# The expert table u copied from DRAM to DRAM, during the mixers, into the order of the expert pass

## The diff under test

Before, each half of a pair is loaded by four DMAs of 128 KB in pieces of 1 KB (256 floats of one expert's row). Now a scratch tensor in DRAM holds u in the order in which the pass reads it; a half of a pair is one DMA of 512 KB with 8 KB for each of 64 partitions. The scratch tensor is filled for each layer by 128 DMAs from DRAM to DRAM of 512 KB in 1 KB pieces, issued by SyncE: between the weight loads of the input projection, in the mixers, and in the start of PEER. Each covers 16 pairs; the load of the first pair of each 16 waits for the 32 copies of that range.

```diff
 # input projection, even layer: after the loads of each weight block
+        s.relay.lay(sp, 2)
...
+MLSTM_LAID, CHUNKS_LAID, HGRN_LAID = 20, 54, 6
...
 # mlstm_prompt, sync
+            s.relay.lay(sp, MLSTM_LAID)
             sp.wait_ge(s.ml_carried.sem, s.ml_carried.at(TT))
...
 # rwkv_chunks
+        @block.sync
+        def _(sp):
+            s.relay.lay(sp, CHUNKS_LAID)
...
-        dve.wait_ge(q.u_loaded[slot].sem, q.u_loaded[slot].at(128 * (pair // 2 + 1)))
+        dve.wait_ge(q.u_loaded[slot].sem, q.u_loaded[slot].at(32 * (pair // 2 + 1)))
...
+RANGES, RANGE = 4, 16
+class Relay:
+    def __init__(self, s):
+        self.s, self.layer, self.next = s, 0, 0
+        self.laid, self.full = s.peer.hid_loaded, []
+        self.pairs = s.nc.dram_tensor("u_by_pairs", [NK // TJ, P, 4, TJ, 256], F32).ap()
+
+    def lay(self, sp, count):
+        s = self.s
+        if not self.next:
+            self.full = [sem.at(16 * 32) for sem in self.laid]
+        src = s.io["peer_u"][self.layer].rearrange("(b p a j) (c f) -> a c p b j f", b=4, p=32, j=TJ, c=4)
+        dst = self.pairs.rearrange("a (c p) b j f -> a c p b j f", c=4)
+        for _ in range(count):
+            part, rest = self.next // 32, self.next % 32
+            c, b, j = rest // (4 * TJ), rest // TJ % 4, rest % TJ
+            these = slice(RANGE * part, RANGE * part + RANGE)
+            sp.dma_start(dst[these, c, :, b, j, :], src[these, c, :, b, j, :]).then_inc(self.laid[part].sem, 16)
+            self.next += 1
+
+    def wait(self, eng, pair):
+        part = pair // RANGE
+        eng.wait_ge(self.laid[part].sem, self.full[part])
...
 def load_u(s, q, eng, layer, pair, half):
-    u_dram = s.io["peer_u"][layer].rearrange("(b p a j) (c f) -> a c p b j f", b=4, p=32, j=TJ, c=4)
-    slot = pair % 2
-    for j in range(TJ):
-        for c in (2 * half, 2 * half + 1):
-            eng.dma_start(q.u[32 * c:32 * c + 32, slot, :, j, :], u_dram[pair, c][:, :, j]).then_inc(
-                q.u_loaded[slot].sem, 16)
+    slot, rows = pair % 2, slice(64 * half, 64 * half + 64)
+    if pair % RANGE == 0:
+        s.relay.wait(eng, pair)
+    eng.dma_start(q.u[rows, slot].rearrange("p b j f -> p (b j f)"),
+                  s.relay.pairs[pair].rearrange("p b j f -> p (b j f)")[rows]).then_inc(q.u_loaded[slot].sem, 16)
...
 # peer_start, sync, for each k of 16
+                if k > 3:
+                    s.relay.lay(sp, (32 * RANGES - s.relay.next) // (HC - k))
...
 # input projection, odd layer, after each weight block from the third on
+            s.relay.lay(sp, 3)
...
 # HGRN, sync, after each load of a modulation block
+                s.relay.lay(sp, HGRN_LAID)
...
 # before the head norm of the even layer
+        s.relay.lay(sp, 10)
```

More of the change, by code:

```diff
@@ L2424, in low_u, with close @@
                               ALU.subtract).then_inc(q.u_ready.sem, 1)
-def load_u(s, q, eng, layer, pair, half):
-    u_dram = s.io["peer_u"][layer].rearrange("(b p a j) (c f) -> a c p b j f", b=4, p=32, j=TJ, c=4)
-    slot = pair % 2
-    for j in range(TJ):
-        for c in (2 * half, 2 * half + 1):
-            eng.dma_start(q.u[32 * c:32 * c + 32, slot, :, j, :], u_dram[pair, c][:, :, j]).then_inc(
-                q.u_loaded[slot].sem, 16)
+RANGES, RANGE = 4, 16
[19 more added lines that the diff above has]
+        eng.wait_ge(self.laid[part].sem, self.full[part])
+    def close(self):
+        assert self.next == 32 * RANGES
+        for sem in self.laid:
+            sem.close(16 * 32)
+        self.layer, self.next = self.layer + 1, 0
+def load_u(s, q, eng, layer, pair, half):
+    slot, rows = pair % 2, slice(64 * half, 64 * half + 64)
[3 more added lines that the diff above has]
+                  s.relay.pairs[pair].rearrange("p b j f -> p (b j f)")[rows]).then_inc(q.u_loaded[slot].sem, 16)
 def high_q(s, q, act, i):
@@ L2745, in peer_hidden @@
     eq4 = lambda ap: ap.rearrange("p h (k a) -> p h k a", a=TOPK)
+    s.relay.close()
     gbuf = q.gbuf.rearrange("p (o a j t) -> p o a j t", o=2, t=GT, j=GJ)
@@ L3265, in peer_hidden @@
         q.ss_stored[i].close(32)
-        q.u_loaded[i].close(128 * NK // TJ // 2)
+        q.u_loaded[i].close(32 * NK // TJ // 2)
         q.hid_stored[i].close(16 * NK // 2)
@@ L3672, in ahead, with laid @@
             o.mods.load(sp, i)
-    split_stage(s, s.proj, groups, True, ahead, cleared, dve_later=masked, scaled_here=True)
+    def laid(sp, b):
+        if b >= 2:
+            s.relay.lay(sp, 3)
+    split_stage(s, s.proj, groups, True, ahead, cleared, dve_later=masked, scaled_here=True, sp_each=laid)
     s.block_made.close(len(LEVELS) - 1)
@@ L4336, in build @@
         q.hid_loaded = [Signal(s, f"hid_loaded{i}") for i in range(4)]
+        s.relay = Relay(s)
         even_layer(s, Buffers(s.bufs.arena))
```

## The program it belongs to

```python
s = einsum('thcd,hckd->thck', q, keys)            # q = x @ w_q
s_top, i_top = top_k(s, 16)
cand = s_top[:, :, 0, :, None] + s_top[:, :, 1, None, :]
best, pos = top_k(cand.reshape(n, 8, 256), 16)
gate = softmax(best)                              # experts: the indices of pos
u = take(u_tab, experts)
act = gelu(einsum('thkd,td->thk', u, x))
out = einsum('thkd,thk->td', take(v_tab, experts), gate * act)
```

## Baseline

| | |
|---|---|
| median of 3 runs | 3923.66 us |
| the profiled execution | 3931.1 us, span 3929.2 us |
| granted TensorE clock, mean | 0.958 |
| PE, VectorE, ScalarE, GpSimd busy | 92%, 73%, 40%, 35% of the span |
| mixer and start of PEER, layer 0 and 1 | about 0 to 740 us, 2060 to 2650 us |
| pass over u, layer 0 and 1 | about 740 to 1380 us, 2650 to 3330 us |
| pass over v, layer 0 and 1 | about 1380 to 2060 us, and from 3330 us |
| DMA moved in all | 921.56 MB in 616319 packets |

### Profiler output for the unedited kernel

The page is one execution under the profiler, slowest core; times in us unless marked ns, Lnnn a source line. Parts: engine busy times, 40 slices in busy tenths (PEclk is TensorE's granted clock), DMA queues, the critical chain, the costliest instruction groups (busy, mean ns, idle before and its releaser), DMA issues. The chain is left out here.

```text
span 3929.2 us, 67836 instructions
## 1 busy us (share of the span) xinstructions
PE 3602.2 (92%) x26536; PEld 3447.4 (88%) x26536; DVE 2876.0 (73%) x5547; ACT 1578.0 (40%) x2912; POOL 1392.2 (35%) x873
## 2 busy tenths in 40 slices
PE   7996889989997999999999978998999899899998
PEld 7984778988997899999989956898899889899998
DVE  6455655899986646888964388589998765688886
ACT  4221323335664533333333254323556454333333
POOL 0000001366656654333520000135666565433331
PEclk9998899999998999999999979999999899999999
DMA  7521135279999988999963242527899999899995
GB/s 224 181 70 49 48 110 100 61 218 274 295 267 327 323 275 297 386 360 378 361 229 97 76 117 72 109 64 208 278 298 268 330 323 288 300 385 377 386 374 199
DMA packets 616319, 921.56 MB, mean 235 GB/s; under 512 B 68057, under 2 KB 516178, under 8 KB 595522
## 3 DMA queue, kind: packets, MB, share of 16 engines
q1 hardware_dynamic: 460948, 564.03, 45.3%
q0 software_dynamic: 78336, 285.25, 20.2%
q10 hardware_dynamic: 76718, 67.96, 6.2%
HBM read 801.10 MB, written 111.56 MB: 232 GB/s over the span
## 5 line engine op out<-in xcount | busy, mean ns | idle before, releaser
L3081 PE MATMUL ps<-h_parts,u_parts 128*128 128x384 f32 x6144 | 1151.9, 345 | 55.9 <-POOL u_parts L2423 28.7
L3081 PEld LDWEIGHTS ps<-h_parts,u_parts 128*128 128x128 f32 x6144 | 1096.6, 194 | 64.7 <-POOL u_parts L2423 40.9
L2423 POOL TENSOR_TENSOR u_parts<-u_turned,u_parts 128x1024 fp32r<-128x1024 f32 x256 | 613.4, 2397 | 526.7 <-ACT u_parts L2418 524.8
L3529 PE MATMUL ps<-w_parts,v_parts 128*128 128x384 f32 x4080 | 729.6, 336 | 13.7 <-DVE w_parts L3321 13.7
L3529 PEld LDWEIGHTS ps<-w_parts,v_parts 128*128 128x128 f32 x4080 | 711.8, 189 | 15.0 <-DVE v_parts L3298 14.8
L3330 POOL DMA_INDIRECT row_places<-in_peer_v_dram,row_index x256 | 392.7, 1534 | 615.3 <-DVE row_sums L3344 573.0
L2418 ACT CAST u_parts<-u_turned 128x1024 fp32r<-128x1024 f32 x256 | 269.2, 1051 | 353.4 <-DVE u_turned L2410 353.1
L2410 DVE STREAM_TRANSPOSE u_turned<-u_rows 128x1024 f32<-128x1024 f32 x256 | 317.2, 1239 | 101.4 <-POOL u_parts L2423 61.7
L3529 PE MATMUL ps<-first_w,first_v 128*128 128x384 f32 x2064 | 373.4, 335 | 6.7 <-PEq L2982 6.1
L3529 PEld LDWEIGHTS ps<-first_w,first_v 128*128 128x128 f32 x2064 | 360.4, 188 | 7.6 <-issue 6.7
L3344 DVE SCALAR_TENSOR_TENSOR row_sums<-row_places,row_hidden,row_sums 128x1024 f32<-128x1024 f32 x252 | 322.0, 1278 | 15.8 <-DMA row_places<-in_peer_v_dram,row_index 14.5
(11 more groups left out here) (680 smaller groups left out, 5660.3 us busy)
## 6 DMA issues: line engine op xcount, KB each, us to landing
u_rows<-in_peer_v_dram SPq DMA_DIRECT2D x86, 1024.0 KB, 11.4
u_rows<-in_peer_u_dram ACTq DMA_DIRECT2D x512, 128.0 KB
u_rows<-in_peer_u_dram SPq DMA_DIRECT2D x512, 128.0 KB
hidden_tiles<-hidden SPq DMA_DIRECT2D x256, 192.0 KB, 5.3
gate_matrices<-h SPq DMA_DIRECT2D x48, 1024.0 KB, 10.5
gates<-gate_matrices SPq DMA_DIRECT2D x32, 1536.0 KB, 10.6
u_turned<-hidden_tiles SPq DMA_DIRECT2D x256, 192.0 KB, 8.8
v_rows<-in_peer_v_dram SPq DMA_DIRECT2D x42, 1024.0 KB, 10.7
```

What stands on the lines that cost most here:

```text
L2423: s.nc.gpsimd.tensor_tensor(q.uTs[:, (n + 1) % 3, 1], q.uT[:, n % 2], q.uTs[:, (n + 1) % 3, 0].bitcast(F32), ALU.subtract).then_inc(q.u_re ...
L3081: ins = mm(ps[:, n % 2, 0:TD], q.uTs[:, (n + 1) % 3, wp, k, :], q.hs[:, xp, k, 0:TD], start=k == 0 and (wp, xp) == (0, 0), stop=k == DT - ...
L3529: ins = nc.tensor.matmul(ps[:, o, 0:TD], q.vs[n % 3][:, vp, o * P:(o + 1) * P], q.ws[n % 3][:, wp, 0:TD], start=n == 0 and (vp, wp) == (0, ...
```

## Forecast, written ahead of the run

The prediction took the pass over u as not purely bound by PE, with late gathered rows holding VectorE and then PE. It summed 2 x (25 - 8) = 34 us saved, so 3890 us, range 3835 to 3950.

## On the chip

Slower: a run takes 3.0% more time than it did.

The kernel became slower: 4049.95 us (median of 4 runs, 4038.69 to 4052.47) against 3923.33 us before, a ratio of 1.0303 with a 95% interval of 1.028 to 1.0326. That is 127 us more, where 34 us less had been forecast. The profiled execution of the changed kernel has a span of 4048.3 us, 119.1 us more than before.

The account below looks back on a forecast made before the run.

Parts of the forecast that it names:

- fewer packets would let these rows land sooner: Passes over u: 8 KB in place of 1 KB pieces land gathered rows sooner, returning 25 us of PE's idle time a layer.
- The chain that the prediction gave: Pass over u: a late row holds VectorE, then the transposed unit (ScalarE waits 165.7 us for it), then GpSimd and PE.
- the 53.0 us: First pass over u: VectorE's wait for gathered rows alone, beside 505 us busy in that stretch.
- a smaller gain: Pass over u: 25 us a layer, not all 64 idle, since gathers stay and their queue shares engines with longer pieces.
- slow case: Copies beside chunk products cost double, outlast 140 us, hold loads; 8 KB pieces delay gathers: 3965 us; chance of slower 0.28.
- put their cost to the stage at nothing: Chunk products, DMA share 0.02: copies placed there mostly fit, with no cost to this stage in the sum.
- The price of the copies: Copies, each layer: 62 ns a packet, so 65536 pieces cost 254 us of all 16 engines; 27648 beside chunk products, 107 us.
- ScalarE's saved issues: Pass over u: three of four u issues go from ScalarE's and SyncE's queues; ScalarE's alone worth little, as it has idle time.
- The 8 us a layer for weights behind copies in the same queue: Weight loads standing behind copies in the same queue: a cost of 8 us a layer.

## Review

### Why the prediction was wrong

The loads of 8 KB pieces made the two passes over u 79.0 us longer, and the copies made the chunk products (the small matmuls of RWKV-7 in layer 0) 40.7 us longer; the span of the profiled execution grew by 119.1 us. The prediction had a gain in the first place and no cost in the second.

**Main cause, first part: the pass over u (+79.0 of 119.1 us).** GpSimd gathers rows of u by indirect DMA for VectorE while the pass loads u. The prediction said that fewer packets would let these rows land sooner and give back 25 us a layer, a size that no row of the trace gave. This step failed with its sign. VectorE's waits for gathered rows rose from 198.1 to 275.1 us over both layers (+77.0), and the passes from 1460.6 to 1539.6 us (+79.0). In layer 0 VectorE's work (561.9 us before, 559.9 after) and its other waits (66.2 and 67.2 us) stayed, and with the waits for rows they fill the pass but for 5 us, so every us of later rows became a us of the pass. The chain that the prediction gave, from a late row over VectorE to the transposed unit and ScalarE, held, and carried a loss: ScalarE's wait for transposed units rose from 176.4 to 270.7 us. The median landing of the gathers in layer 0 went from 7.7 to 8.3 us, the longest from 13.2 to 15.3. With each half of a pair loaded straight from u in 8 KB pieces and no copies at all the passes still took 72.0 us more than before; with the same single loads in 1 KB pieces, 26.4 us more. The size of the pieces, with the order of reading that changed with it, is thus shown as the larger part (45.6 us of the 72.0).

The prediction also read its rows too low: the 53.0 us that it took for all waits for gathered rows are one of three groups, which make 79.0 us in its stretch of 710 to 1350 us and 102.3 us in the whole pass, which ends at 1498 us and not at 1380.

The prediction had named the reason, that the gathers' queue shares the engines with longer pieces, but entered it only as a smaller gain and in its slow case. The Trainium skill's page "DMA: Bandwidth & Descriptors" (section "Queues, rings and completion order") has each DMA engine take turns between its queues, a whole packet of one before it goes to the next. What the runs show fits that: the waits for 4 KB rows grew with the pieces of the other queues (276.5 us against 217.1). In that section of the Trainium skill a packet is a group of descriptors. The profile counts each piece as a packet (the 3968 pieces of 8 KB and 992 small packets on ScalarE's queue in the pass of layer 0 make its 4960); neither the turns nor their unit is seen here.

**Counting packets was the wrong measure.** ScalarE's queue carries half of the loads of u. Its row (packets, MB, share of the 16 engines) in the pass of layer 0, before, after, with single loads straight from u in 8 KB pieces, and with the same in 1 KB pieces:

```profile
q10 hardware_dynamic: 35712, 32.52, 15.6%
q10 hardware_dynamic: 4960, 32.51, 18.3%
q10 hardware_dynamic: 4960, 32.51, 18.2%
q10 hardware_dynamic: 32736, 32.51, 19.5%
```

The packets fell from 35712 to 4960, while the time of the engines rose from 15.6% of 735 us (115 us) to 18.3% of 773 us (141 us) for the same 32.5 MB. In loads that are otherwise alike the larger pieces bought little: 18.2% of 757 us (138 us) against 19.5% of 745 us (145 us) in 1 KB pieces. The rise over before came with the rest of the loads' form, one issue for each half of a pair and one stretch of 1 MB.

**Main cause, second part: the chunk products (+41 us).** The prediction put 54 copies beside these products because the DMA share was 0.02 there, and put their cost to the stage at nothing. This step failed too. The price of the copies held: their 27648 pieces were issued within 92 us and cost 56 ns a packet (104.9% of 16 x 90 us over 26749), against 62 ns forecast. They did not outlast the stage or hold up the loads behind it, as the slow case had it. But by that price they fill the engines for 107 us, and the stage had 104.1 us from its first to its last product, not the 140 that the slow case gave it. What was missed is that an idle DMA share is not the absence of a need: TensorE runs some 1600 matmuls in 50 us here, each with a weight load, and its own instructions come through the same engines. The queues from 424 to 514 us, first before, then after:

```profile
q8 instruction: 22, 0.36, 1.7%
```

```profile
q1 hardware_dynamic: 26749, 26.56, 104.9%
q8 instruction: 12, 0.20, 0.9%
```

In the same 90 us 12 blocks of instructions of 16 KB arrive in place of 22, and 1648 matmuls run in place of 2838; over the whole stage it is 26 blocks in both, for 3311 matmuls and 3313 weight loads, 255 instructions a block. A block takes 1.1 us of an engine before and after. Which waits for which is told by the order of events. The stalls of PE in the changed kernel have no releasing engine ("issue", in brackets the idle time before the row):

```profile
433.54 2.29 PE L1926 MATMUL ps<-arena 64*64 64x64 f32 x39 [3.06 <-issue]
...
440.10 2.25 PE L1926 MATMUL ps<-arena 64*64 64x64 f32 x57 [0.52 <-issue]
...
445.74 0.50 PE L1926 MATMUL ps<-arena 64*64 64x64 f32 x9 [1.32 <-issue]
...
454.57 2.63 PE L1926 MATMUL ps<-arena 64*64 64x64 f32 x43 [4.50 <-issue]
```

Blocks begin to arrive at 431.1, 437.6, 443.3 and 452.1 us, 2.4 to 2.5 us before these four matmuls. All eleven stalls without a releaser of 0.5 us or more in the stage end 2.4 to 2.8 us after the start of a block, and from one such end to the next TensorE starts 256 matmuls and weight loads, once 512. The windows between the first three ends (PE and PEld are the first two counts):

```profile
433.50:440.05 6.55, 6.05 (x128) 5.91 (x127) 2.12 (x5) 1.12 (x3) 0.00 (x0) 0.56 1.06 308
440.05:445.70 5.65, 4.18 (x127) 3.93 (x127) 1.69 (x4) 1.49 (x4) 0.00 (x0) 1.00 1.08 320
```

So TensorE used up one block after the other and stood until the next had come: the stalls are waits for its instructions. They are also not the whole price. The stage as a whole, before and after:

```profile
425.60:529.70 104.10, 98.72 (x3311) 95.15 (x3313) 59.66 (x157) 29.38 (x66) 0.00 (x0) 1.00 0.02 4
426.00:570.80 144.80, 112.11 (x3311) 107.50 (x3313) 59.97 (x157) 29.38 (x66) 0.00 (x0) 0.89 0.68 191
```

For the same 3311 matmuls the waits without a releaser went from 0.3 to 27.6 us, and PE was busy 13.4 us longer at a mean granted clock of 0.89 in place of 1.00; the two make the 40.7 us. In two runs with nothing changed in TensorE's work, the products took 128.0 us with copies in bursts of 1.5 MB and 107.0 us with copies spread out at the same mean rate. That fits a block of instructions standing behind a long row of pieces; that it is held up in the engines' queues is inferred from this, not read from a row. In the input projection, which runs only some 450 matmuls in 50 us, the DMA share rose from 0.55 to 0.79 (100 to 150 us) with no cost. The Trainium skill's page "Runtime: NRT & Kernel Launch" (section "Instruction fetch mechanics") says that instructions come in blocks of 16 KiB, 256 instructions each, over a DMA queue of their own, and calls the cost of crossing from one to the next "mostly hidden". The trace agrees on the size (0.36 MB in 22 packets, 256 instructions between stalls); hidden the cost is here before the change (0.3 us), and not under a DMA share of 1.05 (27.6 us).

**The smaller terms.** No gain from ScalarE's saved issues can be seen, which had been put at little. The 8 us a layer for weights behind copies in the same queue were too much: outside the two passes and the chunk products the kernel differs by less than 1 us in sum.

**What stays open.** With one load for each half of a pair, straight from u and in 1 KB pieces, the passes took 744.6 and 742.4 us and are still 26.4 us over before: VectorE waits 19.0 us more for gathered rows and 22.3 us more for the loads of its own units, and spends some 15 us less on the rest. Whether that comes of one issue in place of four or of reading one stretch of 1 MB stays open. Runs with the old loads scatter from 722 to 739 us for a pass, so some of it may be scatter, but both of these passes lie above that. Why a block of instructions starts late is, as said, inferred.

### What to carry to other kernels

Before a stage with idle DMA engines is filled, look at how many instructions it runs: TensorE, with a matmul and a weight load every 30 ns here, needed a block of 16 KB from those engines every 4 us, and bulk copies belong there only in small portions, so that few pieces stand queued (107.0 us for the stage against 128.0 at the same mean rate). Where an engine is full with work plus waits for small gathers, judge a change of the bulk loads by when the gathers land, and not by the number of packets; longer pieces in another queue delayed them here at the same bytes. A wait of such an engine moved the stage one for one.

### What the runs showed of the hardware

Copies from DRAM to DRAM in 1 KB pieces ran at about 300 GB/s (read), 56 ns a packet, no dearer than the mean packet of before (62 ns). Loads of u in 8 KB pieces took 138 us of all engines for ScalarE's half in one pass, the same loads in 1 KB pieces 145 us, and the loads of before, four issues of 128 KB in 1 KB pieces, 115 us.

A stall was paid twice on TensorE. With half of the copies beside the chunk products, issued in nine groups, TensorE stood idle from 438 to 440.7 us; then the granted clock fell to half (0.50, the level of 1.2 GHz) and the matmuls of 1 us to 24, before full speed came back with 41. The rows are windows of 1 us for PE alone: length, busy and count, PEclk, DMA share, GB/s.

```profile
439.00:440.00 1.00, 0.00 (x0) 1.00 0.63 211
...
442.00:443.00 1.00, 1.00 (x24) 0.50 0.00 0
...
445.00:446.00 1.00, 1.00 (x41) 1.00 0.00 0
```
